# Cross attention and router of a decoder step, rebuilt as one pipeline by token tiles, with a reordered recurrence solve

**Trace summary.** How to read it: one execution, slowest core, us unless ns; L and a number is a source line. 1 busy time by engine, 2 the same in 40 slices (tenths; PEclk the granted TensorE clock), 3 DMA queues, 4 the chain that set the end, 5 groups by cost and what they waited for, 6 DMA issues and landing times. The chain is left out here.

```text
span 2631.3 us, 36216 instructions
## 1 busy us (share of the span) xinstructions
PE 2436.2 (93%) x14768; PEld 1342.5 (51%) x14768; DVE 692.1 (26%) x1285; ACT 431.6 (16%) x888; POOL 127.1 (5%) x181
## 2 busy tenths in 40 slices
PE   7999999999998988877998987999999999999997
PEld 4656765655554566675445554333343433333332
DVE  1044902121212455554202122111111121111113
ACT  1021012333331332221011210000000000000001
POOL 0000003101010011110000000000000000000000
PEclk9999999999998899998999877999999999999999
DMA  5622453667774221014342143999999999999997
GB/s 167 196 65 65 128 161 110 223 226 270 276 269 177 66 69 35 2 33 144 136 160 96 65 156 123 420 409 404 403 404 403 392 403 398 384 388 404 404 420 301
DMA packets 198793, 615.12 MB, mean 234 GB/s; under 512 B 37567, under 2 KB 113150, under 8 KB 147502
## 3 DMA queue, kind: packets, MB, share of 16 engines
q1 hardware_dynamic: 186045, 572.68, 56.8%
q0 software_dynamic: 10272, 35.96, 4.1%
q10 hardware_dynamic: 2320, 4.23, 0.5%
HBM read 600.56 MB, written 15.01 MB: 234 GB/s over the span
## 5 line engine op out<-in xcount | busy, mean ns | idle before, releaser
L360 PE MATMUL bank<-ht,w 128*128 128x320 f32 (+1 forms) x1888 | 567.8, 442 | 3.7 <-PEq L1610 2.6
L2699 PE MATMUL bank<-wexp,fr 128*64 128x512 f32 x2048 | 446.6, 594 | 1.5 <-DVE fr L2568 1.5
L360 PEld LDWEIGHTS bank<-ht,w 128*128 128x128 f32 (+1 forms) x1888 | 342.7, 192 | 141.2 <-issue 30.9
L2699 PEld LDWEIGHTS bank<-wexp,fr 128*64 128x64 f32 x2048 | 146.3, 137 | 286.7 <-issue 285.3
L2755 PE MATMUL bank<-wexp,ut 128*64 128x512 f32 x1024 | 223.5, 594 | 11.2 <-ACT ut L2645 10.6
L2575 DVE TENSOR_TENSOR x<-x,bank 128x512 f32<-128x512 f32 x160 | 110.1, 688 | 373.2 <-PE bank L2712 365.0
L2755 PEld LDWEIGHTS bank<-wexp,ut 128*64 128x64 f32 x1024 | 72.0, 137 | 152.3 <-issue 136.5
L2679 PE MATMUL bank<-oh,hn 128*128 128x256 f32 x512 | 129.4, 396 | 7.0 <-DVE oh L2561 5.7
L2679 PEld LDWEIGHTS bank<-oh,hn 128*128 128x128 f32 x512 | 93.1, 192 | 45.2 <-issue 27.3
L1239 PE MATMUL bank<-work,fr 128*128 128x512 f32 x256 | 114.3, 604 | 0.3 <-PEq L1257 0.3
L2712 PE MATMUL bank<-ys,sg 128*128 128x512 f32 x256 | 114.1, 599 | 0.0
(11 more groups left out here) (426 smaller groups left out, 2336.1 us busy)
## 6 DMA issues: line engine op xcount, KB each, us to landing
wexp<-in_w_e SPq DMA_DIRECT2D x384, 1024.0 KB, 12.0
w<-in_w_in SPq DMA_DIRECT2D x29, 2048.0 KB, 8.9
work<-in_cache_k SPq DMA_DIRECT2D x64, 512.0 KB, 5.4
x<-in_cache_v POOLq DMA_DIRECT2D x64, 512.0 KB, 5.7
work<-in_w_out SPq DMA_DIRECT2D x4, 2048.0 KB, 15.8
work<-in_w_out SPq DMA_DIRECT2D x2, 4096.0 KB, 13.2
work<-in_w_cq SPq DMA_DIRECT2D x1, 4096.0 KB, 13.8
ckk<-in_cache_mem_k SPq DMA_DIRECT2D x8, 512.0 KB, 8.1
```

Source lines behind the costliest of these rows:

```text
L360: ins = e.matmul(self.bank[self.bank_no[n]][:width, 0:TOK], self.w[:, c % 2, k, j:j + width], self.ht[:, k, :], start=(k == 0), stop=(k == ...
L2699: ins = e.matmul(half(bank[u // 4], a_), xg[buf][:, kk, P * h + SLOTS * a_:P * h + SLOTS * a_ + SLOTS], w[:, u % RING, a_, DE * k:DE * k + ...
```

**Timings so far.**

| stretch, us of the span | length | PE busy | DVE busy | ACT busy | granted PE clock | GB/s |
|---|---|---|---|---|---|---|
| 970 to 1208, the core of the recurrence | 238.00 | 190.83 | 121.64 | 59.28 | 0.99 | 25 |
| 1436 to 1548, cross attention | 112.00 | 100.06 | 20.63 | 19.77 | 0.86 | 57 |
| 1548 to 1603, router | 55.00 | 31.11 | 25.24 | 10.81 | 0.54 | 253 |
| 1603 to 2632, experts and final norm | 1029.00 | 994.10 | 182.54 | 72.93 | 0.99 | 384 |

**Task.**

```python
def rmsnorm(x, g):
    xf = x.astype(jnp.float32)
    y = xf * lax.rsqrt(jnp.mean(xf * xf, -1, keepdims=True) + NORM_EPS)
    return (y * g.astype(jnp.float32)).astype(x.dtype)

def step(S, inp):                                   # rwkv_group, one token of the recurrence
    r_t, k_t, v_t, kk_t, a_t, w_t = inp
    sa = jnp.einsum('bhij,bhj->bhi', S, -kk_t)
    S = S * w_t[:, :, None, :] + sa[..., None] * (kk_t * a_t)[:, :, None, :] + v_t[..., None] * k_t[:, :, None, :]
    return S, jnp.einsum('bhij,bhj->bhi', S, r_t)

def cross_attend(h, mk, mv, w_cq, w_co):            # 4 heads x 128 over 256 memory tokens
    B, T, _ = h.shape
    q = (h @ w_cq).reshape(B, T, X_HEADS, X_HEAD_DIM)
    logits = jnp.einsum('bthd,bmhd->bhtm', q, mk.astype(q.dtype)).astype(jnp.float32) * X_HEAD_DIM ** -0.5
    p = jax.nn.softmax(logits, axis=-1)
    o = jnp.einsum('bhtm,bmhd->bthd', p.astype(q.dtype), mv.astype(q.dtype)).reshape(B, T, X_WIDTH)
    return o @ w_co

def hier_route(h, w_rg, b_rg, w_re, b_re):          # top-1 of 4 groups, then top-2 of its 8 experts
    N = h.shape[0]
    g_logits = (h @ w_rg).astype(jnp.float32) + b_rg.astype(jnp.float32)
    grp = jnp.argmax(g_logits, axis=-1)
    p_grp = jnp.take_along_axis(jax.nn.softmax(g_logits, axis=-1), grp[:, None], axis=1)
    e_logits = ((h @ w_re).astype(jnp.float32) + b_re.astype(jnp.float32)).reshape(N, N_GROUPS, EXPERTS_PER_GROUP)
    e_logits = jnp.take_along_axis(e_logits, grp[:, None, None], axis=1)[:, 0]
    vals, loc = lax.top_k(e_logits, TOP_K_EXPERT)
    gates = jax.nn.softmax(vals, axis=-1) * p_grp
    return gates, grp[:, None].astype(jnp.int32) * EXPERTS_PER_GROUP + loc.astype(jnp.int32)

x = x + concat[rw_out, at_out] @ w_out
x = x + cross_attend(rmsnorm(x, g_cross), mk, mv, w_cq, w_co)
y = rmsnorm(x + moe_ffn(rmsnorm(x, g_ffn), ...), g_final)
```

**Modification.** In the core, an iteration's squares are issued before its product with X. In the cross attention the four sequences of a group go to four strips of 32 rows of one bank; the sample's values become the moving operand and are turned afterwards; VectorE takes three of the copies of the keys. The prompt's first tile is normed by chunks, turned and routed inside `cross`; the output products of the other two tiles, their norms, and the router go on in `route`, tile by tile, with a selection for each tile. The sample's output product has two strips of 64 rows. The first two units of expert weights are loaded at the end of `cross`, and the other four in `route`. Buffers are placed anew for this.

```diff
@@ rwkv_core, TensorE, for it in range(nit)
                     if it:
-                        e.wait_ge(x_added, x_at[k] + it)
                         e.wait_ge(sq_read, sq_at[k] + min(2 * it, 2 * nit - 3))
...
-                    for h in range(4):
-                        ins = each(bank[it % 2][:, h * P:(h + 1) * P], up(h), xx[:, h, :])
-                    ins.then_inc(xm_made, 1)
                     if it < nit - 1:
                         for h in range(4):
                             ins = each(bank[SQB[it][0]][:, h * SS:(h + 1) * SS], lo(h), up(h))
...
+                    if it:
+                        e.wait_ge(x_added, x_at[k] + it)
+                    else:
+                        e.wait_ge(x_begun, 2 * k + 2)
+                    for h in range(4):
+                        ins = each(bank[it % 2][:, h * P:(h + 1) * P], up(h), xx[:, h, :])
+                    ins.then_inc(xm_made, 1)
@@ cross, TensorE: logits and values of the sample
-                for b in range(4 * g, 4 * g + 4):
-                    if b % 4 < 3:
-                        turn(b + 1)
-                    e.wait_ge(kt_read, 2 * b + 2)
-                    r = 32 * (b % 4)
-                    for h in range(XH):
-                        ins = e.matmul(bank[LGB[n][0]][r:r + 32, 0:MEM], qx[:, b, 32 * h:32 * h + 32], kts[:, b % 2, h, :], start=(h == 0), stop=(h == XH - 1))
-                    ins.then_inc(qk_made, 1)
+                for h in range(XH):
+                    for b in range(4):
+                        ins = e.matmul(bank[0][32 * b:32 * b + 32, MEM * g:MEM * g + MEM], qx[:, 4 * g + b, 32 * h:32 * h + 32], kts[:, b, h, :], start=(h == 0), stop=(h == XH - 1))
+                ins.then_inc(sl_made, 1)
...
-                    for b in range(4):
-                        for h in range(XH):
-                            c = 32 * b + T * h
-                            for t in range(2):
-                                ins = e.matmul(bank[6][:, c:c + T], cvv[:, b, t, P * h:P * h + P], pt[:, 0, t, c:c + T], start=(t == 0), stop=(t == 1))
+            for g in range(2):
+                for t in range(2):
+                    for b in range(4):
+                        ins = e.matmul(bank[(7, 0)[g]][32 * b:32 * b + 32, :], pts[:, 2 * g + t, 32 * b:32 * b + 32], cvv[:, 4 * g + b, t, :], start=(t == 0), stop=(t == 1))
+                ins.then_inc(sv_made, 1)
+            x_out(5)
+            e.wait_ge(sv_read, 2)
+            for g in range(2):
+                for h in range(XH):
+                    ins = e.matmul(bank[4][:, 32 * (XH * g + h):32 * (XH * g + h) + 32], sv[:, g, P * h:P * h + P],
+                                   ident.rearrange("p (b x) -> p b x", x=32)[:, :, T * h:T * h + T], start=True, stop=True)
+            ins.then_inc(tx_made, 1)
+            e.wait_ge(n_scaled, 1)
+            turn_rows(e, bank, (5, 6), hn, 0, ident, n_turned, n_kept, 0)
+            e.wait_ge(n_kept, 4)
+            e.wait_ge(s_in, 80)
+            router_logits(e, bank[7], ht, wr, P).then_inc(r_made, 1)
@@ cross, TensorE: the order of the stage
-            prompt_logits(0)
-            prompt_logits(1)
-            sample_logits(2)
-            out(0)
-            out(1)
-            x_out(0)
-            sample_logits(3)
-            out(2)
-            x_out(1)
-            out(3)
-            x_out(2)
+            prompt_logits(0)
+            prompt_logits(1)
+            for b in range(4):
+                turn_keys(b)
+            turn_weights(0)
+            sample_logits(0)
+            values(0)
+            turn_keys(4)
+            x_out(0)
+            turn_keys(5)
+            turn_keys(6)
+            x_out(1)
+            turn_keys(7)
+            x_out(2)
+            sample_logits(1)
+            turn_weights(1)
+            x_out(3)
+            values(1)
...
@@ route, TensorE
-            pn(e)
-            e.wait_ge(*turned)
-            e.wait_ge(s_in, 80)
-            for t, (t0, m) in enumerate(TILES):
-                for k in range(KT):
-                    ins = e.matmul(bank[t][:m, 0:NG + NE], ht[:, k, t0:t0 + m], wr[:, k, :], start=(k == 0), stop=(k == KT - 1))
-                ins.then_inc(r_made, 1)
-            e.wait_ge(sel_done, 1)
+            def x_sample(c):
+                for h in range(XH):
+                    for a_ in range(2):
+                        ins = e.matmul(half(bank[2 + c], a_), ots[:, h, P:], wco[:, h, CH * (2 * a_ + c):CH * (2 * a_ + c) + CH], start=(h == 0), stop=(h == XH - 1))
+                ins.then_inc(x_made, 1)
+            x_prompt(2)
+            x_prompt(3)
+            x_sample(0)
+            x_sample(1)
+            e.wait_ge(n_low, 1)
+            e.wait_ge(n_high, 1)
+            turn_rows(e, bank, (4, 5), hn, 1, ident, n_turned, n_kept, 0)
+            e.wait_ge(n_kept, 4)
+            router_logits(e, bank[6], ht[1], wr, P).then_inc(r_made, 1)
+            e.wait_ge(n_low, 2)
+            e.wait_ge(n_high, 2)
...
+            router_logits(e, bank[7], ht[2], wr, SS).then_inc(r_made, 1)
+            e.wait_ge(sel_done, 2)
...
+            e.wait_ge(sel_done, 3)
...
@@ route, VectorE: its order (select works on one tile's logits)
+            select(0)
+            add(0, 1, 2)
+            add(1, 1, 3)
...
+            v.wait_ge(n_rstd, 1)
+            v.tensor_scalar(by_tile(hn[:, 1, :])[:, :, low], by_feature(x1[:, 1, :], P)[:, :, low], st[:, 19:20], None, ALU.mult).then_inc(n_low, 1)
+            add(2, 2, 0)
+            add(3, 2, 1)
+            keep_rows(v, bank, (4, 5), ht[1], gx, n_turned, n_kept, 0)
...
+            select(1)
+            v.wait_ge(r_made, 2)
+            d(v.tensor_tensor(lo[:SS, 2, :], bank[7][:SS, 0:NG + NE], br[:SS, :], ALU.add))
+            select(2)
...
+def turn_rows(e, bank, pair, hn, t, ident, turned, kept, base):
+    for q in range(KT // 4):
+        if q >= 2:
+            e.wait_ge(kept, base + q - 1)
+        for a in range(4):
+            k = 4 * q + a
+            ins = e.transpose(bank[pair[q % 2]][:, a * P:(a + 1) * P], hn[:, t, k * P:(k + 1) * P], ident)
+        ins.then_inc(turned, 1)
+
+def router_logits(e, out, ht, wr, m):
+    for k in range(KT):
+        ins = e.matmul(out[:m, 0:NG + NE], ht[:, k, 0:m], wr[:, k, :], start=(k == 0), stop=(k == KT - 1))
+    return ins
```

More of the change, by code:

```diff
@@ L895, in _ @@
                         ns += 1
+                    if it < 3:
+                        for place in places(ti, q, it + 1):
+                            chain(gi, place)
                 for spot in range(min(nit, 4), 6):
@@ L2108, in _, with keep_rows @@
                 ins.then_inc(t_made, 1)
+def turn_rows(e, bank, pair, hn, t, ident, turned, kept, base):
[6 more added lines that the diff above has]
+        ins.then_inc(turned, 1)
+def keep_rows(v, bank, pair, ht, gx, turned, kept, base):
+    for q in range(KT // 4):
+        v.wait_ge(turned, base + q + 1)
+        v.tensor_tensor(ht[:, 4 * q:4 * q + 4, :], bank[pair[q % 2]][:, :].rearrange("p (a m) -> p a m", a=4),
+                        gx[:, 4 * q:4 * q + 4].unsqueeze(2).to_broadcast([P, 4, P]), ALU.mult).then_inc(kept, 1)
@@ L2129, in cross @@
-    UN = [("p", 0), ("p", 1), ("s", 0), ("s", 1)]
-    nh = lambda u: 4 if u[0] == "p" else 1
-    done = lambda n: sum(nh(u) for u in UN[:n])
+    kt_made, kt_act, kt_dve, sl_made = [sem("c_" + n) for n in ("k_turned", "k_act_taken", "k_dve_taken", "sample_logits")]
+    qx_zero, qx_ready, x_made, x_added = [sem("c_" + n) for n in ("q_zero", "q_spread", "x_made", "x_added")]
+    sv_made, sv_read, tx_made = sem("c_sv"), sem("c_sv_read"), sem("c_sv_turned")
+    n_eps, n_sq, n_sum, n_root, n_rstd, n_scaled, n_turned, n_kept, r_made = [
+        sem("n0_" + n) for n in ("eps", "squares", "sum", "root", "recip", "scaled", "turned", "kept", "logits")]
@@ L2132, in cross, with key_copy @@
+    ident = cw("ident")
     ckd = I["cache_mem_k"][0].rearrange("b (t p) h d -> b p t (h d)", p=P)
     cvd = I["cache_mem_v"][0].rearrange("b (t p) h d -> b p t (h d)", p=P)
-    LGB = [(0, 1), (2, 3), (0,), (0,)]
-    XOB = (7, 1)
+    KB = ((4, 5), (6, 7))
+    XOB = (1, 2)
+    BY_DVE = [(1, 1), (2, 1), (3, 1)]
+    dve_takes = lambda b: sum(1 for z in BY_DVE if z[0] <= b)
+    act_takes = lambda b: 2 * b + 2 - dve_takes(b)
+    def key_copy(b, i):
+        return kts[:, b % 4, 2 * i:2 * i + 2, :], bank[KB[b % 2][i]][:, :].rearrange("p (h s) -> p h s", h=2)
@@ L2140, in _ @@
         def _(sp):
+            sp.dma_start(x1[SS:P, 2, 0:D // 2], x1[0:SS, 2, D // 2:]).then_inc(s_half, 16)
+            for b in range(DB):
+                sp.dma_start(cvv[:, b, :, :], cvd[b]).then_inc(s_v, 16)
             for b in range(4, DB):
@@ L2144, in _, with take @@
+            sp.dma_start(br[:, NG:], I["b_re"][0].partition_broadcast(P)).then_inc(s_in, 16)
             retire(sp)
+            sp.wait_ge(sv_made, 2)
+            for u in range(2):
+                load_expert_unit(sp, I, S, 0, u)
+            sp.wait_ge(s_in, 80)
         @block.scalar
```

(148 more changed lines are left out.)

363 lines of the change are left out of this document (202 added, 161 removed).

**Outcome.** Faster: a run takes 2.6% less time than it did.

The changed kernel takes 2563.32 us (median of 4 runs, 2559.88 to 2566.24) against 2630.88 us (2629.78 to 2635.55) for the kernel before: ratio 0.9735, 95% interval 0.9722 to 0.9747, 67.6 us less. The profiled execution's span went from 2631.3 to 2561.1 us, 70.2 us less.

| from mark to mark | before, us | after, us | less |
|---|---|---|---|
| start to the core's first product (963.3; 960.7) | 963.3 | 960.7 | 2.6 |
| to the first product of the cross attention (1436.0; 1428.4) | 472.7 | 467.7 | 5.0 |
| to the first gather of the experts (1603.2; 1535.1) | 167.2 | 106.7 | 60.5 |
| to the end | 1028.1 | 1026.0 | 2.1 |

A forecast was written before the change was run, and what follows sets the result against it. Nothing else runs beside cross attention and router from 1436 to 1603 us, so savings there should reach the end. Their terms give 50 us, the core 8, in sum 58: 2573 us, range 2546 to 2600.

The forecast's parts named there:

- The sample's values with the attention weights as the loaded operand: Cross attention: 32 products of 512 columns replace 128 of 8 columns, which cost 19.5 us; 15 us saved.
- The sample's logits in four strips: Cross attention: from 14.5 us to about 7, bounded by 64 weight loads of 0.11 us; 7 us saved.
- The sample's output product in two strips: Merged stage: the sample's third of 46.6 us of output products halves; 8 us saved.
- TensorE's waits for norm and selection: Router: waits of 8.5 and 6.9 us; two tiles of three hide behind products, the last remains exposed; 12 us saved.
- A third of the router's logits at full clock: Router: a third of 17.4 us of logits, run at clock 0.54, moves among dense products; 8 us saved.
- Squares first in the core: Core: squares hide ScalarE's copies (waits 8.5 and 5.8 us), VectorE's addition is then waited for openly; 8 us saved.
- The other side: Merged stage: strips share nothing, ScalarE-VectorE handovers stall PE, low clock stays; about 2640 us; chance of slower 0.05.

**Why the prediction came out, and where its steps missed.**

The kernel went from 2630.88 to 2563.32 us; I had forecast 2573, from 2546 to 2600. The main cause of the gain is the merged stage of cross attention and router, 60.5 of the 70.2 us by which the profiled execution became shorter: TensorE has 41.4 us less to do in it, and stands idle for 19 us less. I had counted 50 us there. Runs that put parts back show the sample's values (19 us), the hidden norm (11 us) and the selections by tile (7 us); the strips of the logits and of the output product are read from the traces alone.

- **The sample's values with the attention weights as the loaded operand: right, 15 us forecast, 14.0 measured** (19.5 us before; 3.6 us and 1.9 us of turning after). It is the largest single part that was put back: with these products alone in their old form the kernel took 2583.03 us, ratio 0.9806, some 19 us more. What the sum had not seen is the clock. The old form loads 128 columns for 8 that it multiplies; in that run TensorE was busy all the time, and yet the granted clock went from 1.00 to 0.50, 1.2 of 2.4 GHz, and a load took 307 ns. The Trainium skill, "TensorE: Matmul & The Clock Gate", section "LDWEIGHTS (loading the stationary operand)", gives a load's time in ns as its columns divided by 1.2. An estimate by that page is 128 x 107 ns = 13.7 us; the trace does not agree, with 25.0 us. "TensorEngine Tiling (Array Packing)" of the Trainium skill, section "When to Use Tiling", advises for a narrow moving side to exchange the operands and use four column tiles; the trace agrees, with 19.5 us against 3.6 and 1.9 of turning.
- **The sample's logits in four strips: 7 us forecast, 10.6 measured.** The bound was wrong: I took 64 weight loads of 0.11 us one after another, but 64 products with their loads took 3.9 us. TensorE was loading for only 2.1 us of them, with 64 loads of 0.11 us, so loads of different strips overlap.
- **The sample's output product in two strips: 8 us forecast, 8.5 measured** for all output products together (46.6 to 38.1 us). The sample's own fell from 16.4 to 7.1 us, and some 2.5 of these 9.3 us are clock (0.85 before), as 32 products of a full tile took 13.9 us at full clock.
- **TensorE's waits for norm and selection: right, 12 us forecast, 12.3 measured.** The two waits that I priced, 8.5 us for the selection and 6.9 us for the first norm, became 2.0 + 1.1 us for selections, 12.3 less. All of TensorE's idle time in the stage fell by 19 us; I had left out the 5.8 us ahead of the turned keys. That the chains were hidden, not removed, is shown by two runs: with two tiles' selections moved to the end the stage was 5.2 us longer, with a wait of 6.9 us where 1.1 had been; with the first tile's router ahead of the products that hide its norm TensorE waited 4.7 us, and the kernel took 2574.73 us, ratio 0.9778, some 11 us more.
- **A third of the router's logits at full clock, 8 us: this step failed.** They fell from 17.4 to 13.9 us, 3.5 less. The size did not follow from the reason: a third of 17.4 us is 5.8, and twice the clock gives back half of that, 2.9 us. The reason did not hold either: the first tile's logits, which moved among dense products, took 6.3 us, more than a third of 17.4, at a granted clock of 0.57, although the 16 turning products just ahead of them had 1.00. The clock of the stage's second part rose from 0.56 only to 0.72. What fixes the clock there stays open: with the two selections moved to the end, TensorE's products and waits are the same up to these logits, and there they took 3.8 us; all the router's logits took 12.2 us in that trace.
- **Squares first in the core, 8 us forecast, 6.2 measured there: the mechanism right, the effect on the whole open.** The 14.3 us of waits for ScalarE's copies are gone, and 8.4 us of waits for VectorE's addition came in their place, where the 8 us left them some 6. From the core's first product to the last of its last quad it took 247.4 us before and 241.2 after, 6.2 less; all eight traces have 246.8 and 247.4 us with the old order and 238.2 to 241.3 with the new one. Up to the cross attention 5.0 us were left in this pair of traces, and 7.1 and 7.8 in the two runs that changed the order alone. But the new order alone in the old kernel gave ratio 1.0005 (0.9995 to 1.0014), and the old order put back into the new one cost some 13 us. The first of these lost 11.9 us in the experts' phase of its trace, 1040.0 instead of 1028.1 us; the seven other traces have 1026.0 to 1030.0. The loss lies at two places of the experts' loop, where TensorE waited 11.1 instead of 4.3 us and each wait ended 1.3 to 1.7 us after a packet on the queue that the profile calls instruction. What the order is worth at the end is not settled by this; it depends on the kernel that it stands in.
- **The other side, about 2640 us by handovers that stall TensorE:** it did not come. After the change TensorE is busy for 89.75 of 106.70 us, and its waits on ScalarE's copies of keys are 2.8 us.

That the sum of 58 us came within 10 us of the 67.6 measured is in part luck. By the traces, the clock of the logits (4.5 us too much) and the core's order (3 too much up to the cross attention) stand against the overlap of the logits' loads (3.6 too little) and terms that the sum did not have: some 7 us of other idle time and 4.8 us of other TensorE work in the merged stage, 2.6 us ahead of the core, and 2.1 us in the experts.

**What to carry to other kernels.**

A product of a few columns that loads a full 128 columns of weights costs the load, and a run of them can halve TensorE's clock for itself and for what follows (25.0 us at 0.55, then 6.16 instead of 3.70 us); exchange the operands, so that the wide side moves, and pack the narrow one into strips. A chain of norm and selection on other engines cost nothing here while TensorE had independent products left, so give it to a tile at a time and order the products so that each chain has some behind it. An early stage's gain is to be measured at the end of the kernel: with the core's new order alone the cross attention began 7.8 us earlier in the trace, and the time was the same.

**What the runs showed that was not expected.**

- **Strips overlap without alternating.** With each strip's products issued in a row, four recorded value products for one strip and then four for the next took 3.7 us for 32, where alternating ones took 3.6; with eight logits in a row for a strip, a group went from 1.93 to 4.6 us. The Trainium skill, "TensorEngine Tiling (Array Packing)", section "Key Properties", says that different tiles can load weights and multiply in parallel; the trace agrees, with 3.6 and 3.7 us in the two orders for 32 products of 0.6 us each.
- **The same products ran at another clock from trace to trace.** Behind the same products in the same order, the first tile's router logits took 6.3 us in the changed kernel and 3.8 us with the selections moved to the end. With each strip's products in a row, 7.2 us more of strip products made the stage only 3.0 us longer and the kernel no slower (2563.66 us), as the first two tiles' logits took 8.0 instead of 11.9 us in that trace. A few us of TensorE in one trace of this stage are no measure of an edit.
- **At two places of the experts' loop TensorE waits for no semaphore that the profile shows:** 1.9 and 2.4 us in the kernel before, and 11.1 us in four waits, the longest 4.0, with the core's new order alone, with the clock at 0.62 to 0.69 around and behind the longest. The steps from one pair of experts to the next take 62.6 us in all eight traces, but for the two with these waits and a shorter one near the end; the two took 64.5 to 71.8 us, and each wait ended 1.3 to 1.7 us after a 16 KB packet on the instruction queue had landed. So an edit elsewhere in the kernel went with 12 us here; that it moved the place of the loop's code is a guess that no run tests.
